# The first norm's rows transposed by DMA in a hybrid decoder block on eight cores

**Profile.** How to read it: one execution, slowest core, us unless ns; L and a number is a source line. 1 busy time by engine, 2 the same in 40 slices (tenths; PEclk the granted TensorE clock), 3 DMA queues, 4 the chain that set the end, 5 groups by cost and what they waited for, 6 DMA issues and landing times.

```text
span 2911.2 us, 50905 instructions; the slowest of 8 cores (2901.8 to 2911.2 us)
## 1 busy us (share of the span) xinstructions
PE 2753.5 (95%) x15296; PEld 1315.5 (45%) x15296; DVE 1811.9 (62%) x3886; ACT 1359.0 (47%) x2234; POOL 385.8 (13%) x746
## 2 busy tenths in 40 slices
PE   3469899999999999999999999999999999999997
PEld 1234344444444444444444444444444444444443
DVE  2656756667565766756576675657667565766653
ACT  4355343544545354454535445453544545354442
POOL 0121210202011020201202020120202002020201
PEclk9779999999999999999999999999999999999999
DMA  8989855554545554454555545455554545555354
GB/s 287 321 268 327 253 172 167 163 156 141 178 139 180 167 163 156 143 178 140 179 166 164 155 143 177 142 177 166 166 151 143 177 146 174 166 167 159 119 152 140
DMA packets 201610, 511.55 MB, mean 176 GB/s; under 512 B 26048, under 2 KB 35264, under 8 KB 201344
## 3 DMA queue, kind: packets, MB, share of 16 engines
q1 hardware_dynamic: 177024, 421.52, 48.0%
q0 software_dynamic: 24320, 86.78, 8.1%
HBM read 443.45 MB, written 55.57 MB: 171 GB/s over the span
## 4 chain that ended last, share of the span: by engine, by line
PE 87%; DMA 5%; issue 3%; ACT 2%; DVE 2%; SPq 0%; POOL 0%; DVEq 0%; ACTq 0%; POOLq 0%
PE ps L644 20%; PE ps L660 20%; PE ps L680 19%; PE ps L553 15%; PE ps L626 7%; DMA sb_fT<-ada_w_l 2%; PE ps L530 2%; PE ps L586 1%; DMA sb_wdn<-wdn_bf 1%; PE ps L601 1%; PE ps L563 1%; ACT sb_hTm L735 1%; DVE sb_a1b L1035 1%; PE ps L609 0%; DMA ws_bf<-sb_wsi 0%
## 5 line engine op out<-in xcount | busy, mean ns | idle before, releaser
L680 PE MATMUL ps<-sb_wdn,sb_fT 128*128 128x512 bf16 x2816 | 676.0, 380 | 1.8 <-DMA sb_wdn<-wdn_bf 1.5
L644 PE MATMUL ps<-sb_hTf,sb_wsu 128*128 128x512 bf16 x2816 | 665.1, 380 | 8.6 <-DVE sb_a1b L1035 5.4
L660 PE MATMUL ps<-sb_hTf,sb_wsu 128*128 128x512 bf16 x2816 | 662.6, 379 | 0.0
L1025 DVE SCALAR_TENSOR_TENSOR sb_a1b<-ps,sb_pack,sb_a1b 128x511 f32<-128x511 f32 x352 | 263.1, 748 | 423.6 <-ACT sb_a1b L799 423.4
L553 PE MATMUL ps<-sb_hTm,sb_wsi 128*128 128x512 bf16 x2176 | 503.1, 381 | 8.2 <-ACT sb_wsi L714 4.4
L660 PEld LDWEIGHTS ps<-sb_hTf,sb_wsu 128*128 128x128 bf16 x2816 | 275.5, 98 | 332.3
L644 PEld LDWEIGHTS ps<-sb_hTf,sb_wsu 128*128 128x128 bf16 x2816 | 271.7, 98 | 324.3 <-issue 15.4
L680 PEld LDWEIGHTS ps<-sb_wdn,sb_fT 128*128 128x128 bf16 x2816 | 257.8, 98 | 300.8 <-issue 35.5
L799 ACT ACTIVATE sb_a1b<-ps,sb_pack 128x512 f32<-128x512 f32 x352 | 271.3, 771 | 198.1 <-PE ps L644 196.8
L553 PEld LDWEIGHTS ps<-sb_hTm,sb_wsi 128*128 128x128 bf16 x2176 | 213.4, 98 | 267.9 <-issue 13.5
L695 ACT ACTIVATE sb_junk<-sb_xin 128x1024 bf16<-128x1024 f32 x192 | 202.3, 1054 | 204.4 <-DVE sb_xin L1009 162.5
(11 more groups left out here) (127 smaller groups left out, 2569.8 us busy)
## 6 DMA issues: line engine op xcount, KB each, us to landing
sb_wsu<-wup_bf SPq DMA_DIRECT2D x660, 256.0 KB, 3.0
sb_wdn<-wdn_bf SPq DMA_DIRECT2D x150, 512.0 KB, 3.7
sb_wsi<-ws_bf SPq DMA_DIRECT2D x135, 512.0 KB, 3.8
out<-sb_xin POOLq DMA_DIRECT2D x64, 512.0 KB, 3.9
sb_xin<-x POOLq DMA_DIRECT2D x52, 512.0 KB, 7.5
sb_xin<-w_up_l SPq DMA_DIRECT2D x24, 512.0 KB, 9.5
wup_bf<-sb_wsu POOLq DMA_DIRECT2D x44, 256.0 KB, 7.3
sb_xin<-w_down_l SPq DMA_DIRECT2D x22, 512.0 KB, 6.8
```

Source lines behind the costliest of these rows:

```text
L644: ins = e.matmul(ps[t % 2][:, :], lhsT=wsu[n % NWU][:, 0, kc, :], rhs=hTf[:, kc, :], start=kc == 0, stop=kc == 7)
L660: ins = e.matmul(ps[2 + j % 2][:, :], lhsT=wsu[n % NWU][:, 1, kc, :], rhs=hTf[:, kc, :], start=kc == 0, stop=kc == 7)
L680: ins = e.matmul(ps[tt][:, :], lhsT=fT[:, j, tt * 128:(tt + 1) * 128], rhs=wdn[w % NWD][:, j - DB[b][0], :], start=j == 0, stop=j == NJ - 1)
L1025: e.scalar_tensor_tensor(out=a[:, 1:T], in0=gate[:, 0:T - 1], scalar=fw[:, j, 1:2], in1=a[:, 1:T], op0=ALU.mult, op1=ALU.add).then_inc(dv_ ...
```

**Starting point.**

| what | value |
|---|---|
| time, median of 3 runs | 2921.7 us (2917.59 to 3450.88) |
| the profiled execution's own time | 2912.84 us |
| its span, slowest core | 2911.2 us |
| spans of the eight cores | 2901.8 to 2911.2 us |
| TensorE matmul busy | 2753.5 us, 95% |
| VectorE busy | 1811.9 us, 62% |
| ScalarE busy | 1359.0 us, 47% |
| GpSimd busy | 385.8 us, 13% |
| share of the chain that ended last: TensorE / DMA / issue | 87% / 5% / 3% |
| mean DMA rate of the core | 176 GB/s |

**Task.**

```python
h = rms_norm(x, norm1_g) * (1.0 + sc1) + sh1       # sc1, sh1: one number per feature, from c
proj = h @ w_in + b_in                             # 1024 -> 2304: q, k, v, gb, gc, xs
y_attn = sliding_window_attention(rope(q), rope(k), v, sinks)
y_conv = gc * causal_dwconv3(gb * xs, conv_w)
x = x + g1 * (concat(rms_norm(y_attn), rms_norm(y_conv)) @ w_o)
h = rms_norm(x, norm2_g) * (1.0 + sc2) + sh2
gate, val = h @ w_up                               # 1024 -> 2 x 2816
x = x + g2 * ((silu(causal_dwconv3(gate)) * val) @ w_down)
out = rms_norm(x, final_norm_g)
```

**Modification.** From chunk 2 on (`T1_DMA = 2`) TensorE has no part in `t1`. SyncE waits for each tile of `xn` and issues a transposing DMA from it into `hTm`; ScalarE then scales and shifts `hTm` in place, once all four transfers of the chunk have landed. In the list the first `t1` step is 7.0 units long instead of 1.8 and the others 1.2.

```diff
+T1_DMA = 2
@@ mixer_rounds
     for t in range(5):
-        yield ("t1", t), 1.8
+        yield ("t1", t), 1.8 if c < T1_DMA else 1.2 if t else 7.0
@@ tensor_program
                 elif kind in ("t1", "t2"):
-                    if t == 4:
+                    if t == 4 or kind == "t1" and c >= T1_DMA:
                         continue
@@ scalar_program
                     if kind == "t1":
-                        bank, hT, ac, sh, done = N1_BANK[p], hTm, a1c, modc[:, 0:8], ac_h1
-                        q.wait_ge(pe_n1, 4 * c + p + 1)
+                        bank, hT, ac, sh, done, by_dma = N1_BANK[p], hTm, a1c, modc[:, 0:8], ac_h1, c >= T1_DMA
+                        q.wait_ge(*((d_t1, 64 * (c - T1_DMA + 1)) if by_dma else (pe_n1, 4 * c + p + 1)))
                         q.wait_ge(dv_mod, 3)
                         q.wait_ge(pe_wo, 8 * c)
...
                     for f in range(2):
                         fb = 2 * p + f
-                        e.activation(out=hT[:, fb, :], in_=psb[bank][:, f * 512:(f + 1) * 512], func=AF.Identity,
-                                     bias=sh[:, fb:fb + 1], scale=ac[:, fb:fb + 1]).then_inc(done, 1)
+                        e.activation(out=hT[:, fb, :], in_=hT[:, fb, :] if by_dma else psb[bank][:, f * 512:(f + 1) * 512],
+                                     func=AF.Identity, bias=sh[:, fb:fb + 1], scale=ac[:, fb:fb + 1]).then_inc(done, 1)
@@ sync_program
+                if kind == "n1" and t >= 2 and c >= T1_DMA:
+                    tt = t - 2
+                    q.wait_ge(pe_wo, 8 * c)
+                    q.wait_ge(dv_xn, 8 * c + tt + 1)
+                    e.dma_start_transpose(out=hTm[:, :, tt * 128:(tt + 1) * 128], in_=xn[:, tt, :]).then_inc(d_t1, 16)
```

More of the change, by code:

```diff
@@ L307, in build_nc @@
         pe_n1 = sem("pe_n1")
+        d_t1 = sem("d_t1")
         pe_n2 = sem("pe_n2")
@@ L728, in scalar_program @@
                     else:
-                        bank, hT, ac, sh, done = WO_BANK[p], hTf, a2c, modc[:, 16:24], ac_h2
+                        bank, hT, ac, sh, done, by_dma = WO_BANK[p], hTf, a2c, modc[:, 16:24], ac_h2, False
                         q.wait_ge(pe_n2, 4 * c + p + 1)
```

**Effect.** The kernel needs nearly the same time, 0.47% less.

| what | before | after |
|---|---|---|
| time, median of 9 runs each | 2921.02 us | 2909.39 us |
| ratio after to before, 95% interval | | 0.9953 (0.9941 to 0.9964) |
| span of the profiled execution, slowest core | 2911.2 us | 2908.2 us |
| TensorE matmul busy | 2753.5 us | 2711.9 us |
| length of a chunk, median over 14 chunks and 8 cores | 169.89 us | 168.84 us |

The account below looks back on a forecast made before the run. The prediction took TensorE to bound the kernel where the change acts; 2921.7 us minus 26 us for removed transposes, with no new waiting, gave 2896 us, 8 times in 10 between 2875 and 2975 us.

Parts of the forecast that it names:

- the bound: Around chunk 5's first norm and transposes, TensorE is busy 28.81 of 29.00 us, so work leaving its queue shortens the run.
- The saving: TensorE's queue: 32 transposes fewer a chunk in 14 chunks, 1.8 to 2.3 us each chunk, 25 to 32 us in all.
- the sum: Whole kernel: 2921.7 us minus 26 us gives 2896 us, within 2% of before.
- ScalarE's scales: ScalarE keeps eight scales a chunk, now from SBUF; two take 1.44 us, expected about the same.
- as quick as a plain one: Four added 256 KB transfers a chunk: a plain load lands in 3.0 us, so four transposing ones cost about 12 us.
- The idle 36% of the DMA engines: DMA engines, busy share 0.64: their idle part takes the added 1 MB a chunk within some 18 us.
- some 10 us between the last transfer and the first scale: Between a chunk's last transfer and ScalarE's first scale, the schedule puts a gap of about 10 us.
- the slack: Weight loads behind a transfer: three buffers of 3.45 us a round leave 7 us, less 3.0 us landing: 4 us.
- The way to the slower side: Transposing transfers of 12 us each hold weights and scales; TensorE waits 10 us a chunk: 3036 us; slower by over 2%: 0.22.

**Why the prediction was half right.**

The main cause, outright: taking 32 transposes a chunk out of TensorE's queue saved 29 us over 14 chunks, and some 15 us of it came back (15.1 us by the first profile, 10.8 us by a second), for the most part as waits of TensorE for the weights of the up projection: 10.8 and 7.9 us of idle time, none before. SyncE issues those loads in one in-order queue, and two transposing transfers in a row, with the wait for their rows ahead of them, made loads leave late, 4.6 us in the chunk looked at. With the transfers left out the kernel took 2883.6 us, 0.9899 of the kernel before on the same chip; changed, on another chip, 2909.39 us, 0.9953 of it.

- TensorE was taken to be the bound, 28.81 of 29.00 us busy around the norm and the transposes, so that what leaves its queue shortens the run. Right: with no transfers the median chunk fell from 169.89 to 167.76 us.
- The saving was put at 1.8 to 2.3 us a chunk, 25 to 32 us, and the sum took 26. Right: 2.13 us a chunk, 29 us.
- ScalarE's scales were expected to cost about the same from SBUF as from PSUM. Right: 0.80 us for 0.78 us each.
- A transposing transfer was taken to be as quick as a plain one, 3.0 us to land. It landed in 3.5 us (median; 3.1 to 6.3), a plain one between the same tiles, in a kernel with plain transfers in their place, in 2.4. The Trainium skill, "Advanced Engine Details and Errata", section on the X-bar transpose, says that on trn2 transposing DMAs are as fast as regular ones; this case does not bear that out. Issued by ScalarE, on a queue of their own, the 14.69 MB took 2.7% of the DMA engines' time, and the 421.52 MB of SyncE's queue, nearly all weight loads from HBM, 46.8%: per byte 1.65 times as much.
- The idle 36% of the DMA engines was said to take 1 MB within 18 us. By the row it comes from, 197 GB/s at a busy share of 0.64, it is some 9.5 us; the sum did not use it.
- The schedule was expected to leave some 10 us between the last transfer and the first scale. From that issue to the scale it was 4.8 us, 0.9 us of them after the landing (medians of 14 chunks and 8 cores). It was enough: on the slowest core ScalarE waited for a transfer twice, 1.7 us in all.
- The step that failed is the slack: "4 us of slack for a load behind a transfer", and therefore no loss. The slack was roughly right in size (8.6 us from free buffer to use, less 3.0 of landing, is 5.6). What was not counted was the time of SyncE's queue. In the chunk looked at, the load did not stand behind one transfer but behind two, after a wait for rows (1.8 us past the time the load could go) and two issues of 1.27 us where a weight load takes 0.32, and it landed in 4.68 us. Replacing the transfers by plain ones of equal size, whose pair held the queue for 1.16 us, left nothing of the loss; eight transfers of 4 KB in place of a pair, which held it for 5.0 us, made it 5.9 us a chunk (1.4 us of it by a lower granted clock of TensorE behind the waits); weaving the transposing ones between the loads brought the chunk to 168.10 us and the kernel to 2888.62 us, against 2897.73 us for the changed kernel on the same chip.
- The way to the slower side, transfers at a quarter of the plain rate with 10 us of waiting a chunk, named the right victim, weights held up behind the transfers, at some ten times its size (1.1 us a chunk measured), and for a reason that did not hold: a transfer landed in 3.5 us, not 12.

The forecast of 2896 us was 13 us too low, inside its range and within 2% as forecast; the missing term was the +15 us that came back through late weights, beside a saving 3 us larger than summed.

What stays open: how the loss divides between late leaving and slow landing. The plain transfers changed both. Weight loads issued within 4 us after a transfer landed in 4.03 us in the changed kernel (median; the others 3.27), 3.49 us in the woven order, 3.19 us with the transfers on ScalarE's queue, and 3.85 us behind transfers of 4 KB, so slow landing does not follow the bytes moved; what it follows, such as loads that leave close together once the queue is free, was not tested. The woven order still took 0.34 us a chunk more than no transfers at all; its trace has waits for ScalarE's scales of about that size, but an earlier place for the last transfer was not tried.

**What to carry to other kernels.**

Price a DMA by three numbers: its time to land, the bytes, and how long its issue holds the in-order queue of the engine that issues it; the last is what broke the slack here. Where a queue feeds the bound engine from a ring of buffers, count for the tightest load the wait of whatever stands ahead of it plus all issues ahead of it, and put a slow issue behind a load instead of ahead of one. Moving the issues to an engine that evicts PSUM for the bound engine can be worse: the ratio was 1.0105 with them on ScalarE, 0.9953 with them on SyncE.

**What the runs showed of the hardware.**

- A transposing DMA of 128 x 1024 bf16 between SBUF tiles held the issuing queue for 1.25 to 1.28 us (medians; longest 3.13), on SyncE and on ScalarE alike. A plain one of the same bytes held it for 0.49 us, one of 4 KB for 0.60 us, a weight load of 256 KB from HBM for 0.32 us: in these rows the time of an issue does not follow the size.
- Transposes on TensorE, eight in a row between other matmuls, advanced the queue by 0.45 us, 56 ns each. The Trainium skill, "VectorE: DVE Perf Modes", section on the three transpose paths, has 390 ns for one block on TensorE and 1309 ns by DMA; the trace differs, since blocks in a stream cost a seventh of the first figure here, and a transfer of eight blocks by DMA landed in 3.5 us, 0.44 us a block.
- TensorE's granted clock fell behind a long wait: after 3.23 us of idle time it was 0.53 over the next 3.6 us, and after 2.03 us it was 0.58 over 4.1 us, where eight matmuls took 3.01 us instead of 1.89. In the kernel with the transfers of 4 KB this was 19.7 of the 80 us lost.
- Without such waits the kernel, bound by TensorE, ran 87 of 112 chunks alike to 0.02 us (167.76 us with no transfers, on eight cores), so that the length of a chunk shows differences that the time of whole runs leaves within its interval. With the waits it does so less sharply: two profiles of the changed kernel gave 168.84 and 168.52 us.
